# The down stage of a decoder-trunk kernel: transfers of whole rows for half the partitions in place of half rows for all partitions

## The diff under test

In the down stage (from its second group of four half tiles on) each half tile still comes in two transfers of 256 KB. Each now brings all 1024 columns for 64 partitions, first partitions 0 to 63, then 64 to 127. SyncE waits until `hi` and `lo` of both old quarters of the slot are done before it issues the first of them, and ScalarE waits for both transfers before it rounds either quarter. All bytes, all arithmetic and the buffers stay as they are.

```diff
+    def load_rows(sp, c, s, src):
+        sp.wait_ge(hi_done, 2 * c + 2)
+        sp.wait_ge(lo_done, 2 * c + 2)
+        for r in range(2):
+            at_p = slice(P // 2 * r, P // 2 * r + P // 2)
+            sp.dma_start(raw[at_p, s].rearrange("p a b -> p (a b)"), src[at_p, :]).then_inc(raw_in[s][r], 16)
+
-    def split_hi(act, q0, k, turned=0):
+    def split_hi(act, q0, k, turned=0, rows=False):
 
         act.wait_ge(raw_in[k // 2 % RAW][k % 2], 2 * q0 + 16 * (k // (2 * RAW)) + 16)
+        if rows:
+            act.wait_ge(raw_in[k // 2 % RAW][1 - k % 2], 2 * q0 + 16 * (k // (2 * RAW)) + 16)
         act.wait_ge(mm_done, q0 + k + 1 + turned)
         nc.scalar.copy(hi[k % SPLIT][:], raw_quarter(k)).then_inc(hi_done, 1)
...
-                    load_half(sp, C0 + 4 * i + s, s, expert_v[0, 4 * i + s])
-        load_half(sp, C0 + RAW, 0, expert_v[0, RAW])
+                    load_rows(sp, C0 + 4 * i + s, s, expert_v[0, 4 * i + s])
+        load_rows(sp, C0 + RAW, 0, expert_v[0, RAW])
...
-                load_half(sp, C0 + NK + 4 * i + s, s, expert_v[1, 4 * i + s])
+                load_rows(sp, C0 + NK + 4 * i + s, s, expert_v[1, 4 * i + s])
...
-        halves(act, w_part, split_hi, between, after_pass)
+        halves(act, w_part, lambda *a: split_hi(*a, rows=True), between, after_pass)
```

More of the change, by code:

```diff
@@ L1710, in stream @@
                 for s in range(RAW):
-                    load_half(sp, C0 + 4 * i + s, s, expert_v[0, 4 * i + s])
-        load_half(sp, C0 + RAW, 0, expert_v[0, RAW])
+                    load_rows(sp, C0 + 4 * i + s, s, expert_v[0, 4 * i + s])
+        load_rows(sp, C0 + RAW, 0, expert_v[0, RAW])
         spill(PAIR_U - 1, 1)
         for s in range(1, RAW):
-            load_half(sp, C0 + RAW + s, s, expert_v[0, RAW + s])
+            load_rows(sp, C0 + RAW + s, s, expert_v[0, RAW + s])
         sp.wait_ge(w_mul, UP_CHUNKS + 4)
@@ L1724, in experts_sync @@
                     for s in range(RAW):
-                        load_half(sp, C0 + 8 * i + 4 * h + 4 + s, s, expert_v[0, 8 * i + 4 * h + 4 + s])
+                        load_rows(sp, C0 + 8 * i + 4 * h + 4 + s, s, expert_v[0, 8 * i + 4 * h + 4 + s])
                         if first == 1 and h == 1 and s == 0:
```

## The computation

```python
act = jax.nn.gelu(jnp.einsum('cd,chkd->chk', hc, expert_u[idx]))
return jnp.einsum('chk,chkd->cd', gate * act, expert_v[idx])
```

## Where the time went without the edit

| | |
|---|---|
| time, median of 3 | 2188.78 us |
| profiled execution, its own time | 2188.36 us |
| its span in the trace | 2186.6 us |
| PE busy | 2169.4 us (99%) |
| DVE busy | 1657.1 us (76%) |
| ACT busy | 1216.7 us (56%) |
| chain that ended last: PE | 95% |
| of it L2195 and L2201 (down stage) | 19% and 10% |
| DMA over the span | mean 235 GB/s |

### Profiler output for the unedited kernel

How to read it: one execution, slowest core, us unless ns; L and a number is a source line. 1 busy time by engine, 2 the same in 40 slices (tenths; PEclk the granted TensorE clock), 3 DMA queues, 4 the chain that set the end, 5 groups by cost and what they waited for, 6 DMA issues and landing times.

```text
span 2186.6 us, 55765 instructions
## 1 busy us (share of the span) xinstructions
PE 2169.4 (99%) x16562; PEld 2129.8 (97%) x16562; DVE 1657.1 (76%) x3037; ACT 1216.7 (56%) x2221; POOL 694.7 (32%) x516
## 2 busy tenths in 40 slices
PE   9999999999999999999999999999999999999998
PEld 8999899999999999999999999999999999999997
DVE  8788788887766767888785444476678888888887
ACT  6445366668455445555555544454565665656664
POOL 0322000002011000888888888500255222111120
PEclk9999999999999999999999999999999999999999
DMA  7888666676556556877877887698789998888885
GB/s 246 289 291 286 208 201 211 214 231 228 182 178 211 171 174 181 188 178 187 189 178 169 209 183 185 161 335 279 239 280 323 331 336 312 286 294 293 301 285 187
DMA packets 337994, 514.37 MB, mean 235 GB/s; under 512 B 87276, under 2 KB 126564, under 8 KB 337772
## 3 DMA queue, kind: packets, MB, share of 16 engines
q1 hardware_dynamic: 263244, 427.59, 60.7%
q0 software_dynamic: 58016, 71.54, 13.1%
q10 hardware_dynamic: 16640, 14.16, 2.1%
HBM read 487.87 MB, written 25.24 MB: 235 GB/s over the span
## 4 chain that ended last, share of the span: by engine, by line
PE 95%; DVE 2%; ACT 1%; issue 1%; DMA 1%; SPq 0%; DVEq 0%; ACTq 0%
PE ps L317 21%; PE ps L313 21%; PE ps L314 21%; PE ps L2195 19%; PE ps L2201 10%; ACT hi L296 0%; DVE yc L1063 0%; DVE lo L301 0%; DMA raw<-weights 0%; PE ps L911 0%; PE ps L1402 0%; DVE e L1163 0%; DMA x<-xT 0%; PE ps L875 0%; PE ps L2182 0%
## 5 line engine op out<-in xcount | busy, mean ns | idle before, releaser
L301 DVE TENSOR_TENSOR lo<-raw,hi 128x512 fp32r<-128x512 f32 x1504 | 1028.2, 695 | 451.9 <-ACT hi L296 427.0
L296 ACT CAST hi<-raw 128x512 fp32r<-128x512 f32 x1504 | 924.3, 620 | 702.3 <-PE ps L317 430.4
L313 PE MATMUL ps<-h_hi,hi 128*128 128x264 f32 (+1 forms) x3200 | 821.9, 286 | 1.6 <-DVE h_lo L958 1.6
L314 PE MATMUL ps<-h_lo,hi 128*128 128x264 f32 (+1 forms) x3200 | 820.3, 286 | 0.0
L313 PEld LDWEIGHTS ps<-h_hi,hi 128*128 128x128 f32 x3200 | 602.0, 188 | 8.6 <-issue 5.9
L314 PEld LDWEIGHTS ps<-h_lo,hi 128*128 128x128 f32 x3200 | 602.7, 188 | 0.1
L1749 POOL DMA_INDIRECT w_spill<-chosen,widx x256 | 444.2, 1735 | 265.4 <-DVE widx L1974 186.8
L317 PE MATMUL ps<-h_hi,lo 128*128 128x264 f32 (+1 forms) x3200 | 523.7, 285 | 2.1 <-DVE lo L301 1.9
L2195 PE MATMUL ps<-whl,hi 128*128 128x432 f32 x2048 | 493.8, 361 | 0.5 <-DVE whl L2052 0.5
L317 PEld LDWEIGHTS ps<-h_hi,lo 128*128 128x128 f32 x3200 | 444.3, 188 | 3.8 <-DVE lo L301 3.5
L2195 PEld LDWEIGHTS ps<-whl,hi 128*128 128x128 f32 x2048 | 348.6, 190 | 8.4 <-DVE whl L2052 0.8
(11 more groups left out here) (310 smaller groups left out, 1786.9 us busy)
## 6 DMA issues: line engine op xcount, KB each, us to landing
raw<-u_tiles SPq DMA_DIRECT2D x512, 256.0 KB
raw<-expert_v SPq DMA_DIRECT2D x512, 256.0 KB
raw<-weights SPq DMA_DIRECT2D x480, 256.0 KB
w_spill<-zeros ACTq DMA_DIRECT2D x16, 864.0 KB, 6.0
wld<-w_spill SPq DMA_DIRECT2D x32, 432.0 KB, 4.4
qb<-q_spill POOLq DMA_DIRECT2D x8, 512.0 KB, 6.1
w_spill<-chosen,widx POOLq DMA_INDIRECT x256
u_spill<-ust SPq DMA_DIRECT2D x128, 24.0 KB
```

The costliest lines, as they stand in the source:

```text
L296: nc.scalar.copy(hi[k % SPLIT][:], raw_quarter(k)).then_inc(hi_done, 1)
L301: nc.vector.tensor_tensor(lo[k % SPLIT][:], raw_quarter(k), hi[k % SPLIT][:].bitcast(F32), ALU.subtract).then_inc(lo_done, 1)
L313: pe.matmul(out, a, rhs[0][:, first + j, 0:n], start=start and j == 0, stop=False)
L314: pe.matmul(out, a, rhs[1][:, first + j, 0:n], start=False, stop=False)
```

## A guess before measuring

TensorE was taken to bound the down stage, so cheaper transfers gain nothing. The sum was 2188.8 us plus 39 us for longer raw transfers, with nothing for lost reserve: 2228 us, range 2187 to 2315.

## Measured

Slower: a run takes 6.5% more time than it did.

The changed kernel takes 2333.19 us (median of four runs, 2318.2 to 2341.4) against 2188.53 us: a ratio of 1.0653, 95% interval 1.0633 to 1.0672, or 145 us more. The profiled execution is the quickest of the four (2318.2 us, span 2316.5 us).

The account below looks back on a forecast made before the run.

Parts of the forecast that it names:

- The bound and the direction: Down stage: TensorE bounds it, busy for all 80 us of a stretch, so the change can only leave the time or delay data.
- how much longer the transfers take: Down stage, raw transfers: writing 64 partitions from all engines makes them 28% longer, giving 106% of 650 us, 39 us more.
- the overlap that the forecast counted on: Raw transfers: neighbouring ones go to opposite halves and overlap in part, so 28% longer instead of doubled (155% of 650 us).
- The forecast's estimate from that page of the Trainium skill: Raw transfers: at 196 GB/s for 64 partitions, 256 KB take 1.34 us, 0.12 over a quarter; 508 transfers, some 61 us more.
- the reserve: Down stage slot refill: seven quarters remain of eight, 8.5 us less some 2 us VectorE lag; about nothing left over.
- The 6.1 us: Reserve step: the time after which transfers of the raw tiles' queue land, taken from the profile before the change.
- the first delay: Reserve step: the first half's transfer now waits for the second old quarter, leaving seven quarters of 1.22 us instead of eight.

## Afterwards

### Why the prediction was wrong

**The bound and the direction were right.** The forecast said that TensorE bounds the down stage, so that the change could only leave the time or make the data late. The data came late: ScalarE's wait for the raw tiles rose from 1.2 to 279.0 us, and TensorE, whose matmuls of this stage had waited less than 1 us, stood idle for 92 us of it. But 2228 us was forecast, with a range up to 2315 us, and the kernel took 2333.19 us: 145 us more than 2188.53, where 39 were expected.

**The main cause.** The 64 partitions of a transfer are neighbours in one half of SBUF, and the 16 DMA engines take longer for the same bytes when they write there. This is most of the 145 us: with the same rows, transfers and waits, but every second partition as the destination, the kernel took 2226.34 us, 106.9 us less than the changed one. The engine time per megabyte of the queue that brings the raw tiles was 3.06 us before, 4.19 us with neighbouring partitions and 3.09 us with every second one. With neighbours the engines are busy for the whole stage (share 1.00) at 247 GB/s; the kernel before needed 299 GB/s from 1540 to 2150 us. With the rows of a half tile 8 KB apart in HBM and no longer 1 MB the time did not fall (2344.76 us), so it is the side that is written. A transfer to every second partition has 64 partitions too, so their number alone isn't the cause. The Trainium skill ("SBUF — State Buffer", section "Door 1: The DMA port swizzle") says that partitions 0 to 63 reach only 8 of SBUF's 16 DMA ports and 64 to 127 the other 8; under its map every second partition would reach all 16. The traces agree in the rates (4.19 and 3.09 us a megabyte), though they show no ports.

**The step that failed most: how much longer the transfers take.** The forecast lengthened the raw transfers by 28%, on the guess that neighbouring transfers go to opposite halves and overlap in part, and left the gathers (GpSimd's indexed loads on the other queue) as they were: 39 us. Measured were 37% for the raw queue and 42% for the gathers, which share the engines. Before, the two queues took 67.2% and 20.2% of the engines' time from 1500 to 2150 us; with the measured factors the same sum gives 67.2% x 1.37 + 20.2% x 1.42 = 121% of 650 us, 135 us more. As the engines were busy for the whole stage, this sum has to come near the measured loss (130 us in the profiled execution): it shows which queue took the time, and the kernel with every second partition shows why. By this count the gathers, left out, are some 55 us (20.2% x 0.42 of 650 us). The same page of the Trainium skill, in its section "Can I just issue two DMAs to hit both halves?", reports that two concurrent transfers, one at partition 0 and one at partition 64, gained only 6% over one; that is against the overlap that the forecast counted on. No run here shows two such transfers by themselves; with the gathers beside them the engines moved 247 GB/s at a share of 1.00. The forecast's estimate from that page of the Trainium skill, 61 us, was short too: it priced the raw transfers by themselves.

**The second step that failed: the reserve was priced at nothing.** The reserve is the time between the issue of a transfer and the first use of its data. The forecast worked out that losing a quarter (1.22 us of TensorE's work) leaves about 6.5 us for transfers that land after 6.1 us, said that about nothing is left over, and put no time in the sum. The 6.1 us were those of another, smaller transfer of the queue. The changed order of waiting alone, with half rows for all 128 partitions as before, took 2252.02 us, 63.6 us more, at a DMA share of 0.83: late data without full engines. There the raw transfers on the chain of work that ended last took from 5.96 to 7.80 us (between 1650 and 1750 us), about as long as the 6.5 us left for them or longer. The order of waiting has two halves. With only ScalarE's wait for both transfers the kernel took 16.2 us more, with only the late issue 12.3 us more. So the first quarter is delayed from two sides: its own transfer leaves later, and it must wait for the second one, which leaves with it. The forecast counted the first delay alone, and as free. That the two together cost more than twice their sum fits a reserve that is used up by the first of them, but no run shows this directly.

**How the parts add up.** They don't add freely. The order of waiting with whole rows to every second partition costs 37.9 us (2226.34 against 2188.43), and neighbouring partitions 106.9 us on top. From the other side the order of waiting costs 63.6 us with half rows, and going to whole rows on neighbouring partitions 81.2 us on top. Whole rows on neighbouring partitions without the changed waiting can't be had, as each quarter then needs both transfers, so what the partitions cost with the full reserve stays open. By these two ways of counting the neighbouring partitions cost 81 to 107 us where the forecast had 39, and the order of waiting 38 to 64 us where it had nothing.

**The stalls cost more than their length.** Of the 130 us by which the stage grew in the profiled execution, TensorE was idle for 92; it was also busy for 38 us longer, for as many matmuls. Behind an idle gap of 1.84 us four matmuls took first 1.06 us and then 1.49 us, in place of 0.96, and over 4 us the granted clock was 0.62, partly at 1.2 GHz; over the stage it was 0.98, where it had been 1.00. How the 38 us split between the clock and the slower start behind each gap wasn't measured.

### What to carry to other kernels

A transfer is priced by which partitions it writes and by what else shares the engines, not by its bytes and packets alone: here 64 neighbouring partitions made both queues about 40% slower, while every second partition left the raw queue at its old rate and slowed the gathers by 13%. (In that kernel each expert's row met the weights of another partition; a kernel that uses this must put its weights in the same order of partitions.) Where DMA engines are busy for 0.9 of a stage, such a price must be applied to all queues at once. And a reserve that comes out at about zero isn't free: work out how long before its use each piece must leave and which piece it waits for, since two small delays of the same piece cost 16 and 12 us alone and 64 us together.

### What the runs showed of the hardware that was not expected

- A queue that the change leaves alone slowed with the other: the gathers, which write all 128 partitions, went from 2.63 to 3.75 us of engine time per megabyte and landed after 8.8 us in place of 7.2. With every second partition they took 2.97 us and landed after 8.0 us; why they don't come back in full wasn't tried.
- Whole rows of 4 KB were no great gain for the engines: with every second partition the raw queue took 3.09 us a megabyte, and half rows of 2 KB took 3.06 us in the kernel before. With the changed waiting in both, whole rows on every second partition were still 25.7 us quicker than half rows on all partitions (2226.34 against 2252.02 us); why wasn't tried.
